# The memory's norm, keys and values ahead of the mixer's own projection, in the three phases behind a mixer

## The diff under test

In the three phases the order of TensorE's parts becomes: memory's sum of squares, keys, values, output projection, query, attention, projection back. ScalarE and VectorE split the first three weight blocks (now of the keys), do the whole of the memory's norm and split, then split the mixer's output, and then follow the parts. The blocks loaded in the stage before are those of the keys (`xk`, and `mk` for the third phase) in place of those of the output projection. PSUM banks and their waits change with the order.

```diff
-        self.out = Onto(phase, weights(w_mixed), KD, tiles_of(core.xa), 1.0, self.norm, source=self.mixed.ready)
         self.keys = Project(phase, weights(w_k), (0, 1, 2, 3), None, ...
-                             lambda pe, g: pe.wait_ge(*((phase["copied"], n_keys) if g else (phase["added"], KD))))
-
-        self.query = Project(phase, weights(w_q), (2, 3, 4), self.norm, tiles_of(core.xb), lambda i: big[:, i, :],
-                             first_banks=lambda pe, i: pe.wait_ge(phase["copied"], n_keys))
+                             lambda pe, g: pe.wait_ge(phase["copied"], n_keys) if g else None)
+
+        self.out = Onto(phase, weights(w_mixed), KD, tiles_of(core.xa), 1.0, self.norm, (4, 2, 3), source=self.mixed.ready,
+                        first_banks=lambda pe, i: pe.wait_ge(phase["copied"], n_keys))
+
+        self.query = Project(phase, weights(w_q), (5, 6, 0), self.norm, tiles_of(core.xb), lambda i: big[:, i, :],
+                             first_banks=lambda pe, i: pe.wait_ge(phase["copied"], n_keys + 4))
...
     def tensor_all(self, pe):
-        self.out.tensor_all(pe, lambda pe, i: self.memory.tensor_sum(pe) if i == 1 else None)
+        self.memory.tensor_sum(pe)
         self.keys.tensor_all(pe)
         self.values.tensor_all(pe)
+        self.out.tensor_all(pe)
         self.query.tensor_all(pe)
...
     def scalar_all(self, act):
         st = self.phase.stream
+        for n in range(LEAD):
+            st.split_hi(act, n)
+        self.memory.scalar_squares(act)
+        self.memory.scalar_root(act)
+        self.memory.scalar_upper(act)
         self.mixed.scalar_all(act)
-        self.memory.scalar_squares(act)
-        for i in range(KD):
-            self.out.scalar(act, i)
-            st.split_hi(act, self.out.first + i + LEAD)
-            if i == 2:
-                self.memory.scalar_root(act)
-            if i == 3:
-                self.memory.scalar_upper(act)
         self.keys.scalar_all(act)
         self.values.scalar_all(act)
+        self.out.scalar_all(act)
...
     def vector_all(self, dve):
         st = self.phase.stream
+        for n in range(LEAD):
+            st.split_lo(dve, n)
+        self.memory.vector_joins(dve)
+        self.memory.vector_root(dve)
+        self.memory.vector_lower(dve)
         self.mixed.vector_all(dve)
-        self.memory.vector_joins(dve)
-        for i in range(KD):
-            self.out.vector(dve, i)
-            st.split_lo(dve, self.out.first + i + LEAD)
-            if i == 2:
-                self.memory.vector_root(dve)
-            if i == 4:
-                self.memory.vector_lower(dve)
         self.keys.vector_all(dve)
         self.values.vector_all(dve)
+        self.out.vector_all(dve)
...
-            phase.stream.sync(sp, blocks(io["mix_out"], 0, KD * P, KEPT))
+            phase.stream.sync(sp, blocks(io["xk"], 0, KD * P, KEPT))
```

More of the change, by code:

```diff
@@ L890, in scalar_all @@
             act.activation(self.core.xa[0][:, k, :], self.core.y[:, k, :], ACT.Copy).then_inc(self.phase["y_upper"], 1)
-            if k < LEAD:
-                self.phase.stream.split_hi(act, k)
     def vector_all(self, dve):
@@ L898, in vector_all @@
                               ALU.subtract).then_inc(self.phase["y_lower"], 1)
-            if k < LEAD:
-                self.phase.stream.split_lo(dve, k)
     def ready(self, pe):
@@ L2293, in between @@
             ffn1, mix = ffn1_and_mix(phase, io, layer + 1, to_next)
-            then = blocks(io["mix_out"], (layer + 1) * KD, KD * P, KEPT)
+            then = blocks(io["xk"], (layer + 1) * KD, KD * P, KEPT)
         @block.sync
@@ L2342, in _ @@
         def _(sp):
-            phase.stream.sync(sp, blocks(io["w_out"], 0, KD * P, KEPT))
+            phase.stream.sync(sp, blocks(io["mk"], 0, KD * P, KEPT))
         @block.tensor
```

## The computation

```python
h = h + y @ w_mix_out[l]
h = h + memory_cross_attention(rmsnorm(h, xattn_norm[l]), rmsnorm(mem, mem_norm[l]),
                               xattn_wq[l], xattn_wkv[l], xattn_wo[l])

def memory_cross_attention(h_n, mem_n, wq, wkv, wo):
    q = (h_n @ wq).reshape(bsz, seqlen, XA_HEADS, XA_HEAD_DIM)
    mk, mv = jnp.split(mem_n @ wkv, 2, axis=-1)
    ...
    pr = jax.nn.softmax(s, axis=-1).astype(mv.dtype)
    o = jnp.einsum('bhsm,bmhd->bshd', pr, mv).reshape(bsz, seqlen, D_MODEL)
    return o @ wo
```

## Baseline

| | |
|---|---|
| median of three runs | 3997.82 us (3995.68 to 4002.11) |
| profiled execution, its own time | 4001.08 us |
| profiled execution, span | 3999.3 us |
| mean granted TensorE clock | 0.909 |
| TensorE busy | 3469.1 us, 87% of the span |
| VectorE busy | 2031.8 us, 51% |
| ScalarE busy | 1217.4 us, 30% |

### Profiler output for the unedited kernel

How to read it: one execution, slowest core, us unless ns; L and a number is a source line. 1 busy time by engine, 2 the same in 40 slices (tenths; PEclk the granted TensorE clock), 3 DMA queues, 4 the chain that set the end, 5 groups by cost and what they waited for, 6 DMA issues and landing times. The chain is left out here.

```text
span 3999.3 us, 48877 instructions
## 1 busy us (share of the span) xinstructions
PE 3469.1 (87%) x20862; PEld 2827.4 (71%) x20862; DVE 2031.8 (51%) x2752; ACT 1217.4 (30%) x1734; POOL 0.2 (0%) x4
## 2 busy tenths in 40 slices
PE   7999954679999999999933879999969857999998
PEld 6888843668688888888822858688848634868886
DVE  5344348646353444344378464443432297536565
ACT  3223132114332233232132133332322235434343
POOL 0000000000000000000000000000000000000000
PEclk9999976669999999999966579999989868999999
DMA  3222210004122223232200013122312110312222
GB/s 122 100 95 95 100 37 5 2 2 143 58 95 100 95 95 105 90 107 88 90 7 5 2 54 132 58 101 91 105 41 95 46 71 23 136 53 95 95 96 79
DMA packets 77952, 300.91 MB, mean 75 GB/s; under 512 B 8838, under 2 KB 9478, under 8 KB 77096
## 3 DMA queue, kind: packets, MB, share of 16 engines
q1 hardware_dynamic: 77736, 297.78, 21.4%
HBM read 291.72 MB, written 6.03 MB: 74 GB/s over the span
## 5 line engine op out<-in xcount | busy, mean ns | idle before, releaser
L306 DVE TENSOR_TENSOR w_lo<-ring,w_hi 128x1024 fp32r<-128x1024 f32 (+1 forms) x506 | 650.2, 1287 | 606.0 <-ACT w_hi L299 605.9
L318 PE MATMUL ps<-xa_hi,w_hi 128*128 128x512 f32 x1712 | 676.6, 395 | 101.8 <-DVE w_lo L306 99.8
L299 ACT ACTIVATE w_hi<-ring 128x1024 fp32r<-128x1024 f32 (+1 forms) x506 | 553.1, 1099 | 489.2 <-DMA ring<-in_mix_in_dram 203.3
L319 PE MATMUL ps<-xa_lo,w_hi 128*128 128x512 f32 x1712 | 670.8, 392 | 0.0
L320 PE MATMUL ps<-xa_hi,w_lo 128*128 128x512 f32 x1712 | 670.4, 392 | 0.0
L318 PE MATMUL ps<-xb_hi,w_hi 128*128 128x512 f32 x1248 | 487.9, 391 | 0.0
L320 PE MATMUL ps<-xb_hi,w_lo 128*128 128x512 f32 x1248 | 485.6, 389 | 0.0
L319 PE MATMUL ps<-xb_lo,w_hi 128*128 128x512 f32 x1248 | 485.6, 389 | 0.0
L318 PEld LDWEIGHTS ps<-xa_hi,w_hi 128*128 128x128 f32 x1712 | 323.9, 189 | 179.1 <-DVE w_lo L306 103.1
L319 PEld LDWEIGHTS ps<-xa_lo,w_hi 128*128 128x128 f32 x1712 | 324.6, 190 | 68.4 <-issue 1.7
L320 PEld LDWEIGHTS ps<-xa_hi,w_lo 128*128 128x128 f32 x1712 | 324.1, 189 | 67.6
(11 more groups left out here) (333 smaller groups left out, 3845.6 us busy)
## 6 DMA issues: line engine op xcount, KB each, us to landing
ring<-in_ffn_in_dram SPq DMA_DIRECT2D x176, 512.0 KB, 3.2
ring<-in_ffn_out_dram SPq DMA_DIRECT2D x64, 704.0 KB, 4.0
ring<-in_mix_in_dram SPq DMA_DIRECT2D x58, 512.0 KB, 3.2
ring<-in_up_dram SPq DMA_DIRECT2D x44, 512.0 KB, 3.2
ring<-in_down_dram SPq DMA_DIRECT2D x16, 704.0 KB, 4.0
ring<-in_w_in_dram SPq DMA_DIRECT2D x20, 512.0 KB, 3.2
ring<-in_mix_out_dram SPq DMA_DIRECT2D x16, 512.0 KB, 3.2
ring<-in_xk_dram SPq DMA_DIRECT2D x16, 512.0 KB, 3.2
```

Source lines behind the costliest of these rows:

```text
L299: act.activation(core.w_hi[j][:, 0:width], core.ring[j][:, 0:width], ACT.Copy).then_inc(self.halved, 1)
L306: dve.tensor_tensor(core.w_lo[j][:, 0:width], core.ring[j][:, 0:width], core.w_hi[j][:, 0:width].bitcast(F32), ALU.subtract).then_inc(self ...
L318: pe.matmul(out, hi, x_hi, start=(k == 0), stop=False)
L319: pe.matmul(out, hi, x_lo, start=False, stop=False)
```

## Timing with the edit

Run time went up by 0.74%.

The changed kernel takes 4029.53 us, median of four runs (4026.98 to 4032.16), against 3999.75 us for the kernel before in the same comparison (3995.68 to 4002.11). The ratio is 1.0074 with a 95% interval of 1.0062 to 1.0086: about 30 us slower. The profiled execution took 4027.54 us by its own time and 4025.8 us of span.

What follows compares the result with a forecast made beforehand. TensorE was taken to bound each of the three phases; 13.5 us of later start less 3.1 us of key waits gave 10.4 us a phase, 31 us for three, so 4028 us, range 4014 to 4040.

Steps and rivals of the forecast that it cites:

- The chain puts off the start by 13.5 us: At each phase's start, the memory's load, norm and scalings precede the first key matmul, so TensorE starts 13.5 us later.
- The 2.3 us estimated for sum, root, first lower part and handovers: Part of the memory's work before the first key matmul: these small steps together were estimated at 2.3 us.
- 3.1 us at the keys come back: TensorE's 3.1 us of weight-split waits at the keys should vanish, as the output projection carries no memory work.
- the 19.9 us of idle time: Of the 23.0 us TensorE waited for weight splits in the kernel before, 19.9 were placed before the phase's start.
- No new wait at the key blocks, and none at the query: Later splits follow while TensorE works on three key blocks; the query's first block has seven earlier tiles, costing nothing.
- The sum, 10.4 us a phase and 31 us in all: Later start less returned key waits, 13.5 − 3.1 = 10.4 us a phase, 31 us for three phases.
- The strongest way to no slowdown: Keys and values, 51 us before, lose 7 us instead of 3.1; chain costs 10; 3 us a phase left, about 4006.

## Afterwards

### Why the prediction was right, and where its sizes were off

The main cause of the slowdown is that the memory's load and norm, a chain of short steps that each wait for the one before, stand in front of TensorE's first matmul in all three phases. TensorE starts 16.5 us into the phase where it started 2.9 us in, and 4.6 us of the 13.6 come back later, so each phase is 9.0 to 9.2 us longer up to its first attention score. Three such phases are 27.3 us; the medians differ by 29.8 us and the profiled spans by 26.5 us. With the norm left out of the changed kernel the start moved to 5.8 us and the kernel took 3998.41 us against 4001.64 us for the unchanged one on the same chip: the slowdown was gone, with the new order in place. With the norm in front and TensorE's old order kept, the kernel was slower still, 4041.06 us. So the position of the norm is shown as the cause, 10.7 of the 13.6 us. The other 2.9 are the load and the first split of the memory, which the projection didn't need and the keys do: with the norm left out of both kernels the phases still differ by 2.1 to 2.8 us. Beyond that the order of the projections costs nothing.

The prediction's steps, one by one:

- *The chain puts off the start by 13.5 us.* Right: 13.6. Its links in the trace after, where the phase starts at 899.5 us: load landed and squares begun at 904.3, joins from 906.3, sum and root to 910.5, reciprocal to 912.2, eight scalings to 915.5, first lower part and first matmul at 916.0. The 2.3 us estimated for sum, root, first lower part and handovers are met: 1.8 us from the joins' end to the reciprocal's start and 0.5 us from the last scaling's end to the matmul. The reciprocal and the scalings, 1.75 and 3.26 us, are 5.0 of the 16.5 us. The Trainium skill, "VectorE: DVE Perf Modes", section "Walkthrough: the 8-slice pipeline in each mode", says that the reciprocal is a division iterated in hardware; the trace has it at 1.75 us against 0.48 us for one scaling of the same 256 columns, and no run here shows that the iteration is the reason.
- *3.1 us at the keys come back*, the waits for weight splits that VectorE finished late because of the memory's work. The mechanism was right and the size was short: 4.6 us came back. Counted from one matmul's start to the next, the two waits cost more than their idle time: the keys took 26.6 us before, and 23.1 us in the unchanged kernel with the norm left out, where both waits are gone, so 3.6 us. The sum's two matmuls took another 0.4 us inside the projection and now stand inside the front (from 916.73 to 917.39 us before, where a matmul otherwise follows each 0.23 us). The last 0.6 us lie in the first matmuls of the stretch, which run at half the clock until 908.3 us before, 5.1 us behind the first one, and until 920.6 us after, 4.6 us behind it; about 0.2 us of this is a wait for the fourth tile of the mixer's output, which is now split long before its use. That the waits came from the norm's work between the projection's blocks is shown by the unchanged kernel with the norm left out: each phase was 3.8 to 4.1 us shorter. One reading was loose: the 19.9 us of idle time that the prediction put before the phase's start end at the first matmul, so 2.9 of them lie behind the start. The sum doesn't use them.
- *No new wait at the key blocks, and none at the query.* Right: in the trace after, TensorE waited only 0.8 us between its first key matmul and the first score, and it did so before. That the query loses nothing right behind the projection is shown from the other side as well: with the values put between the two nothing was gained, and the kernel took 4040.98 us.
- *The sum, 10.4 us a phase and 31 us in all.* Each phase measured 9.0 to 9.2. The forecast of 4028 us lies 1.5 us from the median of 4029.53, closer than its terms, and that is luck: the trace accounts for 27.3 us of the 29.8, and the other 2.5 lie within the spread of single runs (5 us among the four).
- *The strongest way to no slowdown* needed a chain of 10 us and 7 us back. Neither came. It put the keys and values before at 51 us; their matmuls took 48.4.

### What to carry to other kernels

In this kernel, preparation that depends on nothing in the phase was cheap only while a busy engine hid it. Before moving such work to the front, add up its links (load, each operation, each handover) from the phase's start to the first matmul that needs it, and set against that sum what the old place cost, read as waits in the stretch where it stood. Here 13.6 us stood against 4.6. An engine that is half idle on average, as VectorE is here at 51%, can still fall behind where extra work is packed between its steps, and the trace shows that as a short wait further on, 3.1 us here.

### What the runs showed of the hardware

In the last part of the attention TensorE's clock stays at 2.4 GHz in some phases and falls to 1.2 GHz for a part of it in others, with the same instructions. TensorE's timeline of the first phase, the kernel before and then the kernel after, from the third transposes to the last weighted sums:

```profile
1069.17 1.04 PE L808 MATMUL ps<-const,big 128*128 128x128 f32 x8
1072.85 3.67 PE L818 MATMUL ps<-big 128*128 128x512 f32 x8 [2.64 <-DVE xa_lo L836]
1076.36 1.04 PE L808 MATMUL ps<-const,big 128*128 128x128 f32 x8
1080.04 3.67 PE L818 MATMUL ps<-big 128*128 128x512 f32 x8 [2.64 <-DVE xa_lo L836]
```

```profile
1077.38 1.04 PE L808 MATMUL ps<-const,big 128*128 128x128 f32 x8
1081.06 5.37 PE L818 MATMUL ps<-big 128*128 128x512 f32 x8 [2.64 <-DVE xa_lo L836]
1086.26 1.04 PE L808 MATMUL ps<-const,big 128*128 128x128 f32 x8
1089.94 5.37 PE L818 MATMUL ps<-big 128*128 128x512 f32 x8 [2.64 <-DVE xa_lo L836]
```

The engine had idled the same 2.64 us ahead of the same eight matmuls, and they took 3.67 us in one kernel and 5.37 in the other; the windows view gives a granted clock of 1.00 and 0.78 for these stretches. It is no effect of the change: from the first score to the start of the last lower part the three phases took 40.8, 40.7 and 45.6 us before, and 44.2, 42.5 and 40.7 after, 127.1 and 127.4 in all. The unchanged and the changed kernel without the norm took 132.3 and 134.7 us there; one trace of each can't show whether that is more than chance. Between the phases of one execution the difference is up to 4.9 us, which is why the phases up to the first score tell small effects apart here better than the times do. The Trainium skill, "TensorE: Matmul & The Clock Gate", section "What's actually happening", says that "the default state is throttled, and activity releases the throttle"; the trace agrees at each phase's start, where the granted clock is 0.50 and the first matmuls run at half the clock (before, 512 columns each 0.43 us until 908.3 us, then each 0.23), but it doesn't show why the same idle gap lowers the clock in one attention and not in another.
